# A streaming-encoder block on eight cores: last stage's buffers, gates held in the ring, layer norm over four banks

## The diff under test

1. Stage B's buffers move: `wp[0]` to 44 KB and the `hT` tile to 32 KB of the shared area, where stage A's early buffers are free sooner; the others move into the place of `W1`. SP loads the first `hT` and the first piece `w_s[0]` at fill 6 of stage A's last tile, ahead of its waits; a semaphore of its own (`d_wv`) says that this piece is converted. Pieces 1 and 2 stay behind the waits.
2. In the last tile the 12 gate fills of blocks 2 to 7 come ahead of pa, and their sigmoids go into ring slots 16 to 21, which units 548 to 553 have left; `PACE` has stage B ready up to them 7 ticks before the end of the list and gives them the ticks from there to the last one (657). The pa and pb weights of the last tile come in two pieces of four blocks each (`sp_wp`).
3. The last chain's y goes from DVE straight into `ya3[:, 3, :]`; SP reads only three quarters of `ya3` back from `y_s`.
4. `AHEAD, BETWEEN, BEHIND, PSTEP` go from 9000, 1500, 2600, 9000 to 4200, 600, 2100, 7000.
5. `ln_c` and `ln_vn` of a block stand side by side, at z2, z3, ga0 and gb0; s may begin only after gb0.

```diff
-    wp = [uview(8 * KB * i, 8 * KB, BF16) for i in range(3)]
-    hT3f = uview(24 * KB, 8 * KB, BF16)
+    wp = [uview(o * KB, 8 * KB, BF16) for o in (44, 8, 16)]
+    hT3f = uview(32 * KB, 8 * KB, BF16)
...
+        if t == NT - 1:
+            for oc in range(2, 8):
+                B_ORDER += [("ga", t, oc), ("gb", t, oc)]
         for oc in range(8):
             B_ORDER += [("pa", t, oc), ("pb", t, oc)]
-            if oc < 6:
+            if oc < 6 and t < NT - 1:
                 B_ORDER += [("ga", t, oc + 2), ("gb", t, oc + 2)]
...
+    HELD_FROM = 7
-            (T4, a_end(7)), (NTK, START[NO["pa", NT - 1, 0]] - 1)]
+            (T4, a_end(7)), (NTK - HELD_FROM, START[NO["ga", NT - 1, 2]] - 1),
+            (LAST_TICK, START[NO["pa", NT - 1, 0]] - 1)]
...
-    AHEAD, BETWEEN, BEHIND, PSTEP, DSTEP, NEARLY, SLACK = 9000, 1500, 2600, 9000, 20000, 2, 1
+    AHEAD, BETWEEN, BEHIND, PSTEP, DSTEP, NEARLY, SLACK = 4200, 600, 2100, 7000, 20000, 2, 1
...
+    def held_slot(x):
+        return (U0[NBA - 1] + 16 + x[2] - 2) % NRING
...
+        if held(FILLS[f]):
+            return O_TICK[held_after(FILLS[f])] < len(PE_TO)
...
-        need = {"s": ("z", 3), "pa": ("s", 3), "o": ("pb", 7)}
+        need = {"s": ("gb", 0), "pa": ("s", 3), "o": ("pb", 7)}
...
+            if kind == "mm" and a == NT - 1 and m == 6:
+                yield at(START[NO[kind, a, m]])
+                e.wait_ge(v_hb, NB)
+                e.wait_ge(d_hTs[0], 16 * (NT // 2))
+                sp_hT(e, 0)
+                e.wait_ge(t_f, NO["mm", NT - 2, 15] + 1)
+                e.wait_ge(d_wv, 16)
+                sp_w(e, 0, None)
...
-        sp_hT(e, 0)
-        for i in range(3):
+        for i in range(1, 3):
             sp_w(e, i, None)
...
+                if t == NT - 1 and kind == "gb":
+                    yield at(due)
+                    if m < 5:
+                        sp_w(e, 13 * t + 6 + m, x)
+                    elif m < 7:
+                        sp_wp(e, 13 * t + 6 + m, m - 5, x)
+                    else:
+                        sp_w(e, 13 * t + 13, x)
+                if t == NT - 1 and kind == "pb" and m == 3:
+                    yield at(due)
+                    sp_w(e, 13 * t + 14, x)
...
-                    e.dma_start(out=ya3f, in_=y_s[t].rearrange("p c t -> p (c t)")).then_inc(d_ya, 16)
+                    e.dma_start(out=ya3[:, 0:n, :], in_=y_s[t][:, 0:n, :]).then_inc(d_ya, 16)
...
                 if m == 0 and kind == "pa":
                     e.wait_ge(d_ya, 16 * (t + 1))
+                    if t == NT - 1:
+                        e.wait_ge(v_y, NCH)
...
+                if held(x):
+                    e.wait_ge(t_o, held_after(x) + 1)
...
+                e.activation(out=gate(x), in_=bank(*x), func=AF.Sigmoid).then_inc(a_f, 1)
...
                 elif m == 2:
-                    ln_vn(e, t, 1)
+                    ln_cvn(e, t, 0)
                 elif m == 3:
-                    ln_vn(e, t, 2)
-                    ln_vn(e, t, 3)
+                    ln_cvn(e, t, 1)
             elif kind == "ga" and m == 0:
                 dve_g(e, t, 7)
                 dve_gs(e, t, 3)
+                ln_cvn(e, t, 2)
+            elif kind == "gb" and m == 0:
+                ln_cvn(e, t, 3)
...
+        if ch == NCH - 1:
+            e.wait_ge(v_gs, 4 * NT)
-        e.scalar_tensor_tensor(out=zab[ch % 4], in0=OB, ...
+        e.scalar_tensor_tensor(out=ya3[:, 3, :] if ch == NCH - 1 else zab[ch % 4], in0=OB, ...
```

More of the change, by code:

```diff
@@ L350, in build_nc @@
         ZT.append(ZT[-1] + (1.0 if x[0] == "z" else WSUM / len(SB_OF[SBS[x[1]][4]])))
+    for r in range(NTK, LAST_TICK):
+        ZT.append(ZT[-1] + 1.0)
     PACE = [(ZT[max(r0, 0)], c0) for r0, c0 in PACE]
     def ideal(r):
-        r = ZT[min(r, NTK)]
+        r = ZT[min(r, LAST_TICK)]
         if r <= 0:
@@ L397, in dve_can @@
         kind, a, m = x
-        if kind == "s" or kind == "vl":
+        if kind == "s" or kind == "vl" or held(x):
             return False
@@ L418, in sums_plan @@
         return sums_plan(r, n - 1)
-    for r in range(1, NTK + 1):
+    for r in range(1, LAST_TICK + 1):
         if len(PE_TO) > r:
@@ L588, in sp_fill @@
                     sp_xr(e, 4 * t + 2)
+                if t == NT - 1 and kind == "gb":
[9 more added lines that the diff above has]
+                    sp_w(e, 13 * t + 14, x)
                 if kind == "s" and m == 1:
-                    yield at(START[NO["pa", t, 0]] if t == NT - 1 else due)
+                    yield at(due)
                     e.wait_ge(v_g, 8 * t + 8)
                     e.wait_ge(v_gs, 4 * t + 4)
-                    for p in range(4):
+                    n = 4 if t < NT - 1 else 3
+                    for p in range(n):
                         e.wait_ge(d_y[p], 16 * (t + 1))
-                    e.dma_start(out=ya3f, in_=y_s[t].rearrange("p c t -> p (c t)")).then_inc(d_ya, 16)
-                if kind == "pb" and m < 7:
+                    e.dma_start(out=ya3[:, 0:n, :], in_=y_s[t][:, 0:n, :]).then_inc(d_ya, 16)
+                if kind == "pb" and m < 7 and t < NT - 1:
                     yield at(due)
@@ L782, in pe_fill @@
             elif kind in ("pa", "pb"):
-                w = piece(e, 13 * t + 3 + m, False)
-                o = 2048 if kind == "pa" else 2560
+                if t == NT - 1:
+                    w = piece(e, 13 * t + 11 + m // 4, kind == "pa" and m % 4 == 0)
+                    o = m % 4 * 1024 + (0 if kind == "pa" else 512)
+                else:
+                    w = piece(e, 13 * t + 3 + m, False)
+                    o = 2048 if kind == "pa" else 2560
                 if m == 0 and kind == "pa":
                     e.wait_ge(d_ya, 16 * (t + 1))
+                    if t == NT - 1:
+                        e.wait_ge(v_y, NCH)
                 if m == 0 and kind == "pb":
@@ L793, in pe_fill @@
                 b, hf = m // 2, m % 2
-                w = piece(e, 13 * t + 11 + hf, b == 0).rearrange("p (c n) -> p c n", c=8)
+                w = piece(e, 13 * t + (13 if t == NT - 1 else 11) + hf, b == 0).rearrange("p (c n) -> p c n", c=8)
                 for c in range(8):
@@ L952, in act_fill @@
                     emptied(e, *x)
-                    s_ = (sga if kind == "ga" else sgb)[m % 2]
+                    s_ = gate(x)
                     e.activation(out=s_, in_=s_, func=AF.Sigmoid).then_inc(a_g, 1)
@@ L956, in act_fill @@
                 filled(e, *x)
-                if 8 * t + m >= 2:
+                if held(x):
+                    e.wait_ge(t_o, held_after(x) + 1)
+                elif 8 * t + m >= 2:
                     emptied(e, *(("pa" if kind == "ga" else "pb",) + ((t, m - 2) if m >= 2 else (t - 1, m + 6))))
-                e.activation(out=(sga if kind == "ga" else sgb)[m % 2], in_=bank(*x), func=AF.Sigmoid).then_inc(a_f, 1)
+                e.activation(out=gate(x), in_=bank(*x), func=AF.Sigmoid).then_inc(a_f, 1)
             elif kind == "o" and m in (2, 4, 6):
@@ L963, in act_fill, with gate @@
         act_os(e, NT - 1, 3)
+    def gate(x):
+        h = ("ga", "gb").index(x[0])
+        if held(x):
+            return ring[:, held_slot(x), h * 512:(h + 1) * 512]
+        return (sga, sgb)[h][x[2] % 2]
     def act_T(e, blk):
@@ L1237, in dve_empty @@
                 emptied(e, *(("pa" if kind == "ga" else "pb",) + ((a, m - 2) if m >= 2 else (a - 1, m + 6))))
-            e.tensor_copy(out=(sga if kind == "ga" else sgb)[m % 2], in_=bank(*x)).then_inc(v_f, 1)
+            e.tensor_copy(out=gate(x), in_=bank(*x)).then_inc(v_f, 1)
         elif kind in ("pa", "pb"):
@@ L1248, in dve_empty @@
                 e.wait_ge(v_m, 8 * a + m - 1)
-            e.tensor_tensor(out=tm[(2 * m + h) % 4], in0=bank(*x), in1=(sga, sgb)[h][m % 2], op=ALU.mult).then_inc(v_f, 1)
+            e.tensor_tensor(out=tm[(2 * m + h) % 4], in0=bank(*x), in1=gate(g), op=ALU.mult).then_inc(v_f, 1)
         else:
@@ L1352, in dve_y @@
         emptied(e, "vl", qt, 0)
-        e.scalar_tensor_tensor(out=zab[ch % 4], in0=OB, scalar=vl[:, 4 * qt + p:4 * qt + p + 1], in1=zab[ch % 4],
+        if ch == NCH - 1:
+            e.wait_ge(v_gs, 4 * NT)
+        e.scalar_tensor_tensor(out=ya3[:, 3, :] if ch == NCH - 1 else zab[ch % 4], in0=OB, scalar=vl[:, 4 * qt + p:4 * qt + p + 1], in1=zab[ch % 4],
                                op0=ALU.add, op1=ALU.mult).then_inc(v_y, 1)
@@ L1428, in pool_wc @@
         dst, src = WC[n]
-        e.dma_start(out=dst, in_=src).then_inc(d_wc, 16)
+        e.dma_start(out=dst, in_=src).then_inc(d_wv if n == 0 else d_wc, 16)
     with nc.Block() as block:
```

60 lines of the change are left out of this document (35 added, 25 removed).

## The computation

```
h = RMSNorm(x)
q, k, v, z_a, u, v_b, z_b, g_a, g_b = split(h @ w_in)      # 4 x 512, 3 x 512, 2 x 1024 columns
y_a = stick_breaking_attention(q, k, v) * silu(z_a)         # 8 heads x 64, causal, over 4096 positions
vn  = layer_norm(gelu(v_b)) in 8 groups of 64
y_b = gelu(u) * (masked w_s @ vn + b_s) * silu(z_b)         # mixed within chunks of 128 positions
merged = sigmoid(g_a) * (y_a @ w_up_a) + sigmoid(g_b) * (y_b @ w_up_b)
out = RMSNorm(x + merged @ w_out)
```

## Where the time went without the edit

| | us |
|---|---|
| median of 3 runs (1833.7 to 1901.39) | 1857.2 |
| the profiled execution | 1834.62 |
| its span, slowest core (cores: 1816.1 to 1832.8) | 1832.8 |
| PE busy | 1500.9 (82%) |
| DVE busy | 1212.4 (66%) |
| ACT busy | 1156.4 (63%) |

### One profiled run, no edit

One profiled execution on the slowest core, in us unless ns is written; L12 is line 12 of the kernel. 1 busy time (PEld: TensorE's weight loads), 2 busy tenths in 40 slices (PEclk: granted clock), 3 DMA queues, 4 the chain that ended last, 5 costly groups with the idle time before them and its releaser, 6 DMA issues.

```text
span 1832.8 us, 26480 instructions; the slowest of 8 cores (1816.1 to 1832.8 us)
## 1 busy us (share of the span) xinstructions
PE 1500.9 (82%) x7287; PEld 563.9 (31%) x7287; DVE 1212.4 (66%) x1684; ACT 1156.4 (63%) x1420; POOL 166.1 (9%) x164
## 2 busy tenths in 40 slices
PE   2668888879967688879879977987988888798676
PEld 1323333323322233323323322333333232233222
DVE  1323556666665856876786786688678668776943
ACT  1234767768766566867767676685778558566611
POOL 2111101101000000200110010011001001001100
PEclk9889999989988899989999998999989899899978
DMA  9578675553523233334323532433343233234213
GB/s 192 161 130 154 127 144 97 117 129 73 109 80 107 97 102 133 132 116 159 143 95 104 185 132 81 147 141 107 112 176 122 91 121 138 110 124 178 105 68 137
DMA packets 122893, 228.02 MB, mean 124 GB/s; under 512 B 49792, under 2 KB 88192, under 8 KB 115584
## 3 DMA queue, kind: packets, MB, share of 16 engines
q1 hardware_dynamic: 79536, 193.83, 31.7%
q0 software_dynamic: 43216, 32.51, 10.9%
HBM read 200.09 MB, written 53.48 MB: 138 GB/s over the span
## 4 chain that ended last, share of the span: by engine, by line
PE 55%; DVE 13%; issue 13%; ACT 10%; DMA 7%; DVEq 1%; POOL 0%; ACTq 0%; SPq 0%; POOLq 0%
PE ps L773 10%; PE ps L728 8%; PE lp L827 8%; PE ps L859 6%; PE ps L790 6%; PE ps L800 5%; ACT ring L1014 3%; PE lp L831 3%; PE lp L841 2%; DVE ring L1337 2%; PE ps L760 2%; DVE ring L1345 2%; PE ps L731 2%; PE ps L766 2%; ACT L L1024 2%
## 5 line engine op out<-in xcount | busy, mean ns | idle before, releaser
L1014 ACT ACTIVATE ring<-lp 128x1024 f16<-128x1024 f32 x576 | 584.8, 1026 | 432.3 <-PE lp L827 279.1
L1337 DVE TENSOR_TENSOR ring<-ring 128x1024 f16<-128x1024 f16 x500 | 343.3, 687 | 178.4 <-ACT ring L1014 169.5
L1345 DVE TENSOR_TENSOR ring<-ring,X 128x4096 f16<-128x4096 f16 x144 | 329.0, 2286 | 103.6 <-ACT X L1030 103.6
L827 PE MATMUL lp<-q,kT 64*128 64x512 bf16 x1152 | 255.7, 440 | 80.7 <-ACT ring L1014 55.0
L773 PE MATMUL ps<-U 128*128 128x512 bf16 x1024 | 258.8, 389 | 12.7 <-ACT U L959 4.3
L728 PE MATMUL ps<-U 128*128 128x512 bf16 x768 | 195.9, 400 | 15.2 <-DVE U L1202 8.5
L859 PE MATMUL ps<-ring,dvb 128*64 128x512 f16 x1152 | 168.5, 418 | 27.5 <-DVE ring L1345 27.4
L827 PEld LDWEIGHTS lp<-q,kT 64*128 64x128 bf16 x1152 | 80.4, 132 | 327.5 <-issue 326.0
L790 PE MATMUL ps<-U 128*128 128x512 bf16 x512 | 142.2, 413 | 32.7 <-DVE U L1276 12.3
L766 PE MATMUL ps<-U 128*128 128x512 bf16 x512 | 131.8, 393 | 15.4 <-DVE U L1147 12.7
L800 PE MATMUL ps<-U 128*128 128x512 bf16 x512 | 129.1, 391 | 9.8 <-DVE U L1316 6.4
(11 more groups left out here) (95 smaller groups left out, 1514.1 us busy)
## 6 DMA issues: line engine op xcount, KB each, us to landing
U<-w_s SPq DMA_DIRECT2D x64, 768.0 KB, 4.4
U<-w_s SPq DMA_DIRECT2D x40, 1024.0 KB, 5.8
U<-x SPq DMA_DIRECT2D x60, 512.0 KB, 6.1
out<-U POOLq DMA_DIRECT2D x32, 512.0 KB, 3.5
hT_s<-U SPq DMA_DIRECT2D x8, 1024.0 KB, 6.9
U<-hT_s SPq DMA_DIRECT2D x8, 1024.0 KB, 7.1
dvb<-dv_s SPq DMA_DIRECT2D x20, 256.0 KB, 5.2
dvb<-dv_s SPq DMA_DIRECT2D x36, 128.0 KB, 4.2
```

The costliest lines, as they stand in the source:

```text
L827: ins = e.matmul(ps[:, hh * 512:(hh + 1) * 512], lhsT=kT[HP[hh], p, base + i:base + 128 * G:G], rhs=qb[ch % 4][HP[hh], :], start=True, sto ...
L1014: e.activation(out=ring[:, k % NRING, :], in_=ZP[TICK["z", k] % 2], func=AF.Sigmoid, scale=-0.125).then_inc(a_sig, 1)
L1337: e.tensor_tensor(out=ring[:, k % NRING, :], in0=ring[:, (k - 1) % NRING, :], in1=ring[:, k % NRING, :], op=ALU.mult).then_inc(v_pr, 1)
L1345: e.tensor_tensor(out=ring[:, k:k + 4, :], in0=ring[:, k:k + 4, :], in1=Xb[s % 4].unsqueeze(1).to_broadcast([128, 4, 1024]), op=ALU.mult). ...
```

## A guess before measuring

PE sets the pace from 553 to 1722 us, in lockstep with DVE and ACT; DVE bounds to 1758. 1834.6 - 15 - 6.3 - 22.9 - 1.3 + 10 - 4 + 0 = 1795.1 us, range 1773 to 1828.

## On the chip

New time over old: 0.9701, so faster.

The changed kernel takes 1783.6 us (median of 5 runs) against 1834.8 for the kernel before (median of 5). The ratio is 0.9701, with an interval of 0.9652 to 0.9751; on a second chip, against other runs of the kernel before, it was 0.9726 (0.9707 to 0.9745). All ratios leave disturbed runs out, so the first is not quite the quotient of the two medians (0.972). Forecast were 1795.1 us, 2.15% less, in a range of 1773 to 1828.

The account below looks back on a forecast made before the run.

Parts of the forecast that it names:

- the rival in which the switches gain: At the switches, c comes up to 2 us sooner in 15 of 33: -15 to -20, 1775 to 1780 us; chance 0.14.
- Early first transfers, -15: Change from stage A to B: PE's 14.32 us wait for hT and weights goes, with the slow restart; -15 us.
- slow restart: First four matmuls after the weights wait at stage B's start took 1.86 us against 0.89; forecast to go too.
- The rival that the next load is late: Start of stage B: u or the next batch's loads come late, 7 us stay, 1803 us; chance 0.03.
- Gates out of the tail, -22.9: Tail from pa to o: 37.9 us falls to 15 (14.3 to 17) with only pa and pb left; -22.9 us.
- The second half of w_out, -1.3: Tail: this load no longer queues behind the gate pieces, so its 1.31 us wait goes; -1.3 us.
- y straight into ya3, -6.3: Tail: last y skips DRAM, removing the way from 1758.85 to 1765.19 us ahead of pa; -6.3 us.
- Gates into the attention, +10: From about 1733 us to pa: 22.6 us of gates partly fill PE's 13.55 us idle; +10 us (4 to 22.6).
- the rival in which the moved work is paid in full: Attention's end: gates cost 22.6 instead of 10, layer norm gains nothing; 1812 us, chance 0.19.
- Layer norm over four banks, -4: Stage B fills: a third of the 12.7 us PE waits on DVE's z goes, s does not wait; -4 us.
- Shorter runs of fills at the switches, 0: 33 switches from 553 us: some 50 us lost ahead of c, as much won back; 0 (-15 to +20).
- Slow matmuls after the new waits: PE drops to the lower clock after each c wait, 0.98 us at 43 switches, 42 us: 1837 us; chance 0.04.

## Review

### Why the prediction was right, and where it was wrong

The time lies in the range, 11.5 us below the point, and the sign was forecast. It lies between the forecast's neutral switches and the rival in which the switches gain (1775 to 1780), and the runs bear out the rival's side: the switches gained. By its steps:

- *Early first transfers, -15:* right in mechanism and place. 15.0 us at the first v fill (12.5 by the medians), some 11 (8 to 13) in the time of this part alone. The slow restart that was added to the 14.32 us did not go with the wait: it went only together with the new switch values. The rival that the next load is late falls: no u fill waits for weights.
- *Gates out of the tail, -22.9:* 24.1. PE did set the pace: 13.98 us for pa and pb, without the slow start that I allowed for.
- *The second half of w_out, -1.3:* o to the end is 1.8 us shorter.
- *y straight into ya3, -6.3:* nothing that the run without it shows (0.9710). The step was priced against the tail of the kernel before, where y had no cover; the same change puts 12.9 us of gates between the last output and pa. It was counted twice with the next one.
- *Gates into the attention, +10:* 5.2 in the stretch and 4.9 more from the last output to pa make 10.1 (9.5 by the medians), but not by the way given, and only beside the new values. Beside the old ones it was 20.3 and 3.0 (18.7 together by the medians), which is the price of the rival in which the moved work is paid in full. I read the plan, which hands PE fills in the ticks after 651, and "some 3 us" left behind the last group; the loop in `pe_main` takes fills up only inside `if r < NTK`, so 12.9 us were left. Moving that line showed it.
- *Layer norm over four banks, -4:* nothing beside the new values, and "s does not wait" was wrong: s waits 11.9 us for its last step. By the medians its waits are 9.2 us longer than with the old places (24.6 against 15.4), near the +11 that I had named as the bound, and the waits of u, z and the gates are 11.4 us shorter (13.2 against 24.6) and pay for it.
- *Shorter runs of fills at the switches, 0:* the term that was mis-sized. The loss was right (some 50 forecast, 52.5 measured). Of the gains, the 42.0 us of waiting for the sigmoid fell by 28.8, less than I put in; "part of the other waits" was the larger item, 34 us at the fills on the kernel before, and I gave it no number. The sum is -21 us alone, already beyond the bounds of this step (-15 to +20), and about -43 to -49 in the changed kernel. That the parts would depend on each other so strongly, no step considered: held gates pay with short runs (some 18 to 23 us) and hardly with long ones.
- The forecast total came nearer than its parts, since what was missed at the switches and what was counted for y and norm partly cancel. That it came so near is in part luck.
- *Slow matmuls after the new waits:* came at some switches and were outweighed. After the last wait for the logarithm PE's next four matmuls are as slow as in the earlier trace rows; the granted clock of these 1.7 us is 0.53:

```profile
1714.69 0.59 PE L899 MATMUL lp<-L,cstb 128*128 128x512 f16 x2 [2.07 <-ACT L L1090]
1715.12 1.79 PE L825 MATMUL ps<-U 128*128 128x512 bf16 x4
```

  PE waits 52.5 us ahead of c, in 31 places of up to 3.0 us. Behind 7 of them the clock stood at 1.2 GHz for over 1 us of the 4 us that followed; before, it did so behind 3 of 8. But in the whole stretch the time at 1.2 GHz on these two cores fell from 161 to 128 us, and the mean granted clock rose from 0.93 to 0.95. So the rival's "after each c" was wrong: 24 of 31 such waits had no such stretch behind them. The Trainium skill's sentence on the default state ("TensorE: Matmul & The Clock Gate", "What's actually happening") agrees with such a wait and the slow row behind it. What I made of it for the total does not agree with the 128 us.

### What to carry to other kernels

Work kept ready to fill a known wait should be sized to what the other engines can take from it in that time, not to the wait: here fills that PE made while ACT and DVE were bound elsewhere came back as waits for a bank (40.3 us around the switches, 17.0 with shorter runs). Price parts of a change against the kernel that the other parts leave, not against the kernel before, above all where one part moves work into the gap that another part closes. Where a plan and a loop carry the work out, read the loop: work is done where it is emitted. And compare several cores before a difference of 5 us in one stretch is believed: the cores of one execution differed by more.

### What was not expected of the hardware

The same 7287 matmuls took some 10 us less, with more waiting ahead of each switch. The medians of PE's busy time, over the cores with all their records: 1493.9 us before, 1483.8 after; 1491.6 with the new values alone, 1497.0 with the early transfers alone, 1484.9 with both and the norm, 1479.7 in the changed kernel with the norm put back, and 1494 to 1501 in the kernels with the old values and the rest. So the faster clock came where new values and early transfers stood together, and not from the norm. The time at 1.2 GHz between the first v fill and the last output goes the same way: by the medians of the eight cores 157 us before, 136 with the new values alone, 127 after, and 162 or more with the old values and the rest. Which waits it was that no longer slowed the clock was not separated, so the cause stays open.
